# Separate scratch areas for constant masks, chained x requests, and z units between the transposes of a conv/S5 block

## The edit

There are four parts. The constant masks get areas of their own in a scratch tile in place of one shared buffer, and GpSimd makes all index ramps before VectorE's compares. The request of x tile 1 waits until tile 0 has landed, and that of tile 2 until tile 1 has. Two units of filler in place of one run before `ameta`, and one more runs after it and before the bias broadcast and the convolution. The z units of the convolution branch, which ran after all transposes of the convolution output, now run between them: after the transposes of block b come the four z units of block b-1.

```diff
@@ -334,10 +334,22 @@
         WUs = [[dsrc() for _ in range(4)] for _ in range(2)]
 
 
-        io = SMP.ap.rearrange("p a b -> p (a b)")[:, 0:256]
-        S.op("pool", lambda e: e.iota(io[:, 0:240], [[1, 240]], base=0, channel_multiplier=-1,
-                                      allow_small_or_imprecise_dtypes=True), w=(SMPb,))
-        ts(IDP.ap, io[:, 0:240], 0.0, None, ALU.is_equal, r=(SMPb,), w=(IDPb,))
+        IOS = T("ios", [128, 1024], F32, D0 + 94208)
+        ioff = [0]
+
+        def scratch(n):
+            o = ioff[0]
+            ioff[0] += n
+            assert ioff[0] <= 1024
+            return IOS.ap[:, o:o + n], IOS.buf(4 * o, 4 * o + 4 * n)
+
+        def iota(ap, pat, base, cm, b):
+            S.op("pool", lambda e: e.iota(ap, pat, base=base, channel_multiplier=cm,
+                                          allow_small_or_imprecise_dtypes=True), w=(b,))
+
+        io0, io0b = scratch(240)
+        iota(io0, [[1, 240]], 0, -1, io0b)
+        ts(IDP.ap, io0, 0.0, None, ALU.is_equal, r=(io0b,), w=(IDPb,))
         seq = list(range(6)) + ["m"] + list(range(6, NTILE))
         NSEQ = len(seq)
 
@@ -363,8 +375,8 @@
         ev_x = {0: load_x(0)}
         for c in range(4):
             load_wu(0, c)
-        ev_x[1] = load_x(1)
-        ev_x[2] = load_x(2, (ev_x[0],))
+        ev_x[1] = load_x(1, (ev_x[0],))
+        ev_x[2] = load_x(2, (ev_x[1],))
         dma("sp", PRM.ap, prm_d, dsrc(), w=(PRMb,))
         for n in range(4):
             mm(ps[n], ON1.ap, G1R.ap[:, n * 512:(n + 1) * 512], True, True, r=(ON1b, G1Rb), w=(PB[n],), signal=True)
@@ -449,36 +461,39 @@
         assert D0 + 94208 + 3584 + 512 <= TOP
 
         def consts():
-            def iota(ap, pat, base, cm, b, dt_ok=True):
-                S.op("pool", lambda e: e.iota(ap, pat, base=base, channel_multiplier=cm,
-                                              allow_small_or_imprecise_dtypes=True), w=(b,))
-
+            va, vab = scratch(128)
+            vb, vbb = scratch(16)
+            v16, v16b = scratch(16)
+            v8, v8b = scratch(8)
+            vp, vpb = scratch(1)
+            vs = [scratch(128) for _ in range(3)]
+            w1, w1b = scratch(128)
+            w2, w2b = scratch(16)
+            iota(va, [[1, 128]], 0, -1, vab)
+            iota(vb, [[-1, 16]], -112, 1, vbb)
+            iota(v16.bitcast(I32), [[-1, 16]], 16, 1, v16b)
+            iota(v8.bitcast(I32), [[-1, 8]], 8, 1, v8b)
+            iota(vp, [[0, 1]], 0, 1, vpb)
+            for par in range(2):
+                iota(vs[par][0], [[1, 8], [0, 16]], 8 * par, -1, vs[par][1])
+            iota(vs[2][0], [[1, 16], [0, 8]], 0, -1, vs[2][1])
             iota(IOT.ap, [[1, NCH]], 0, 0, IOTb)
             iota(JJ.ap[:, 0:8], [[-1, 8]], 7, 0, JJb)
             iota(JJ.ap[:, 8:16], [[1, 8]], 1, 0, JJb)
             S.op("pool", lambda e: e.memset(HPI.ap, PI / 2.0), w=(HPIb,))
-            v = io[:, 0:128]
-            iota(v, [[1, 128]], 0, -1, SMPb)
-            v2 = io[:, 128:256]
-            ts(v2, v, 64.0, None, ALU.is_equal, r=(SMPb,), w=(SMPb,))
-            stt(PERM.ap, v, -64.0, v2, ALU.is_equal, ALU.subtract, r=(SMPb,), w=(PERMb,))
-            iota(io[:, 0:16], [[-1, 16]], -112, 1, SMPb)
-            ts(MK7.ap, io[:, 0:16], 0.0, None, ALU.is_equal, r=(SMPb,), w=(MK7b,))
-            for n, dst, db in ((16, MK16, MK16b), (8, MK8, MK8b)):
-                vi = io[:, 0:n].bitcast(I32)
-                iota(vi, [[-1, n]], n, 1, SMPb)
-                ts(vi, vi, n - 1, None, ALU.bitwise_and, r=(SMPb,), w=(SMPb,))
-                cp("dve", io[:, 64:64 + n], vi, r=(SMPb,), w=(SMPb,))
-                ts(dst.ap, io[:, 64:64 + n], 0.0, None, ALU.is_equal, r=(SMPb,), w=(db,))
+            ts(w1, va, 64.0, None, ALU.is_equal, r=(vab,), w=(w1b,))
+            ts(MK7.ap, vb, 0.0, None, ALU.is_equal, r=(vbb,), w=(MK7b,))
+            stt(PERM.ap, va, -64.0, w1, ALU.is_equal, ALU.subtract, r=(vab, w1b), w=(PERMb,))
+            ts(vp, vp, 64.0, None, ALU.is_lt, r=(vpb,), w=(vpb,))
+            for n, vi, vib, dst, db in ((16, v16, v16b, MK16, MK16b), (8, v8, v8b, MK8, MK8b)):
+                ts(vi.bitcast(I32), vi.bitcast(I32), n - 1, None, ALU.bitwise_and, r=(vib,), w=(vib,))
+                cp("dve", w2[:, 0:n], vi.bitcast(I32), r=(vib,), w=(w2b,))
+                ts(dst.ap, w2[:, 0:n], 0.0, None, ALU.is_equal, r=(w2b,), w=(db,))
+            ts(SGN.ap, vp, 2.0, -1.0, ALU.mult, ALU.add, r=(vpb,), w=(SGNb,))
             ts(MK8H.ap, MK8.ap, 0.5, None, ALU.mult, r=(MK8b,), w=(MK8Hb,))
-            iota(io[:, 0:1], [[0, 1]], 0, 1, SMPb)
-            ts(io[:, 0:1], io[:, 0:1], 64.0, None, ALU.is_lt, r=(SMPb,), w=(SMPb,))
-            ts(SGN.ap, io[:, 0:1], 2.0, -1.0, ALU.mult, ALU.add, r=(SMPb,), w=(SGNb,))
             for par in range(2):
-                iota(v, [[1, 8], [0, 16]], 8 * par, -1, SMPb)
-                ts(SEL8.ap[:, par, :], v[0:16, :], 0.0, None, ALU.is_equal, r=(SMPb,), a=(SEL8b,))
-            iota(v, [[1, 16], [0, 8]], 0, -1, SMPb)
-            ts(SEL16.ap, v[0:16, :], 0.0, None, ALU.is_equal, r=(SMPb,), w=(SEL16b,))
+                ts(SEL8.ap[:, par, :], vs[par][0][0:16, :], 0.0, None, ALU.is_equal, r=(vs[par][1],), a=(SEL8b,))
+            ts(SEL16.ap, vs[2][0][0:16, :], 0.0, None, ALU.is_equal, r=(vs[2][1],), w=(SEL16b,))
 
         def params():
             P = PRM.ap
@@ -1175,8 +1190,9 @@
             for _ in range(n):
                 next(gen, None)
 
+        fillg(2)
+        ameta()
         fillg(1)
-        ameta()
         dma("sp", DWB.ap, dw_b.partition_broadcast(128), dsrc(), w=(DWBb,))
         build_wc(1, 0)
         build_wc(1, 1)
@@ -1235,16 +1251,6 @@
                    signal=(t == 7))
             return pT, bk
 
-        for b in range(8):
-            hs = [yc_tr(b, h) for h in range(2)]
-            for h, (pT, bk) in enumerate(hs):
-                act(YC.ap[:, b, h * 1024:(h + 1) * 1024], pT, AF.Silu, bias=PRM.ap[:, PR_LNB + b:PR_LNB + b + 1],
-                    scale=PRM.ap[:, PR_LNG + b:PR_LNG + b + 1], r=(PB[bk], PRMb),
-                    w=(YCB[b][2 * h], YCB[b][2 * h + 1]))
-            fillg(1)
-        for _ in gen:
-            pass
-
 
         GR = [T(f"gr{i}", [128, 2048], BF16, D0 + 57344 + 4096 * i) for i in range(4)]
         GRb = [t.buf() for t in GR]
@@ -1280,23 +1286,37 @@
             dma("pool", MW[s].ap, src, MWs[s], w=(MWb[s],))
             return s
 
-        def zc_phase():
-            for i in range(8, 16):
-                for n in range(4):
-                    z_unit(i, n, YC, YCB)
-                if i < 10:
-                    load_z(i + 4)
-                elif 12 <= i < 14:
-                    load_z(i + 2)
-                if i >= 11 and len(w4) < 2:
-                    j = len(w4)
-                    w4.append([load_gw(16 + j), load_gw(32 + j), load_mw(wcv_d[j]), load_mw(wss_d[j])])
-
         w4 = []
-        zc_phase()
-        while len(w4) < 2:
+
+        def load_w4():
             j = len(w4)
             w4.append([load_gw(16 + j), load_gw(32 + j), load_mw(wcv_d[j]), load_mw(wss_d[j])])
+
+        def zc_m(i):
+            for n in range(4):
+                z_unit(i, n, YC, YCB)
+            if i < 10:
+                load_z(i + 4)
+            elif 12 <= i < 14:
+                load_z(i + 2)
+            if i >= 11 and len(w4) < 2:
+                load_w4()
+
+        for b in range(8):
+            hs = [yc_tr(b, h) for h in range(2)]
+            for h, (pT, bk) in enumerate(hs):
+                act(YC.ap[:, b, h * 1024:(h + 1) * 1024], pT, AF.Silu, bias=PRM.ap[:, PR_LNB + b:PR_LNB + b + 1],
+                    scale=PRM.ap[:, PR_LNG + b:PR_LNG + b + 1], r=(PB[bk], PRMb),
+                    w=(YCB[b][2 * h], YCB[b][2 * h + 1]))
+            fillg(1)
+            if b > 0:
+                zc_m(7 + b)
+        for _ in gen:
+            pass
+        zc_m(15)
+
+        while len(w4) < 2:
+            load_w4()
 
         def pmm(w_, wb_, src, srcB, n, bk):
             for k in range(8):
```

## What the kernel has to compute

```python
xn = _rmsnorm(h, norm_g)
proj = jnp.einsum("bld,de->ble", xn, w_in)              # single combined projection
v_c, g_c, z_c, u_s, z_s, gl_c, gl_s = _split_columns(proj)
y_c = _conformer_conv(v_c, g_c, z_c, dw_w, dw_b, ln_g, ln_b)  # GLU, conv of width 31, LayerNorm, silu, * silu(z_c)
y_s = _s5_scan(u_s, lam_re, lam_im, log_step, b_re, b_im, c_re, c_im, d_skip)
y_s = jax.nn.gelu(y_s)
y_s = y_s * jax.nn.sigmoid(jnp.einsum("ble,ef->blf", y_s, w_glu) + b_glu)
y_s = y_s * jax.nn.silu(z_s)
gate_c = jax.nn.sigmoid(gl_c + b_gate[:D_MODEL])
gate_s = jax.nn.sigmoid(gl_s + b_gate[D_MODEL:])
merged = (gate_c * jnp.einsum("ble,ed->bld", y_c, w_conv)
          + gate_s * jnp.einsum("ble,ed->bld", y_s, w_ssm))
h = h + jnp.einsum("bld,de->ble", merged, w_out)
out = _rmsnorm(h, final_g)
```

## Where the time went without the edit

| what | value |
|---|---|
| profiled execution, time | 1696.1 us |
| profiled execution, span of the slowest core | 1694.5 us |
| spans of the 8 cores | 1686.1 to 1694.5 us |
| mean granted TensorE clock, by core | 0.995 to 0.998 |
| TensorE busy | 1649.5 us (97%) |
| VectorE busy | 728.1 us (43%) |
| ScalarE busy | 513.7 us (30%) |
| GpSimd busy | 60.5 us (4%) |

### One profiled run, no edit

The page is one execution under the profiler, slowest core; times in us unless marked ns, Lnnn a source line. Parts: engine busy times, 40 slices in busy tenths (PEclk is TensorE's granted clock), DMA queues, the critical chain, the costliest instruction groups (busy, mean ns, idle before and its releaser), DMA issues.

```text
span 1694.5 us, 22937 instructions; the slowest of 8 cores (1686.1 to 1694.5 us)
## 1 busy us (share of the span) xinstructions
PE 1649.5 (97%) x8974; PEld 799.3 (47%) x8974; DVE 728.1 (43%) x1116; ACT 513.7 (30%) x739; POOL 60.5 (4%) x129
## 2 busy tenths in 40 slices
PE   5999999999999999999999999999999999999998
PEld 3544555555554444455554444444444444444443
DVE  4672788788830003375724311111111337543333
ACT  4753677777731110013321611111111000021111
POOL 1000000000000001000000000000000000000000
PEclk9999999999999999999999999999999999999999
DMA  9813122323257224992141303022221435454443
GB/s 227 227 63 50 47 67 58 81 57 78 54 113 137 50 38 55 116 113 48 27 92 31 57 13 63 1 38 38 38 38 38 139 116 182 162 184 149 149 150 124
DMA packets 33468, 148.58 MB, mean 88 GB/s; under 512 B 3969, under 2 KB 7169, under 8 KB 24193
## 3 DMA queue, kind: packets, MB, share of 16 engines
q0 software_dynamic: 13456, 58.20, 22.4%
q1 hardware_dynamic: 19906, 88.91, 15.1%
HBM read 178.03 MB, written 40.89 MB: 129 GB/s over the span
## 4 chain that ended last, share of the span: by engine, by line
PE 91%; ACT 4%; DMA 4%; issue 1%; DVE 1%; POOL 0%; DVEq 0%; ACTq 0%; SPq 0%; POOLq 0%
PE ps L257 89%; PE ps L260 2%; DMA wu<-wu 2%; ACT cs L229 1%; DMA dwb<-dw_b 1%; DMA xt<-x 1%; ACT L229 1%; ACT yc L229 0%; ACT wv L229 0%; ACT gst L229 0%; DVE xs L245 0%; ACT tt L229 0%; ACT xs L231 0%; DVE h L245 0%; POOL wu L263 0%
## 5 line engine op out<-in xcount | busy, mean ns | idle before, releaser
L257 PE MATMUL ps<-xm,wr 128*128 128x512 bf16 x1280 | 296.1, 379 | 1.6 <-ACT gst L229 1.6
L257 PE MATMUL ps<-wb,xm 128*128 128x512 bf16 x1024 | 226.6, 382 | 0.0
L257 PE MATMUL ps<-xm,zr 128*128 128x512 bf16 x1024 | 223.0, 379 | 0.0
L257 PE MATMUL ps<-wo,m 128*128 128x512 bf16 x1024 | 221.2, 379 | 0.0
L257 PEld LDWEIGHTS ps<-xm,wr 128*128 128x128 bf16 x1280 | 119.8, 98 | 129.5 <-issue 4.9
L257 PE MATMUL ps<-xm,gr 128*128 128x512 bf16 x768 | 169.7, 379 | 0.0
L257 PEld LDWEIGHTS ps<-wo,m 128*128 128x128 bf16 x1024 | 100.2, 98 | 120.8
L257 PEld LDWEIGHTS ps<-wb,xm 128*128 128x128 bf16 x1024 | 100.1, 99 | 120.2 <-issue 5.2
L257 PEld LDWEIGHTS ps<-xm,zr 128*128 128x128 bf16 x1024 | 99.7, 98 | 118.2
L231 ACT ACTIVATE jk<-h 128x2048 bf16<-128x2048 f32 (+1 forms) x19 | 31.2, 1641 | 324.8 <-DVE h L245 324.8
L257 PE MATMUL ps<-wu,xm 128*128 128x512 bf16 x512 | 116.8, 386 | 8.1 <-DMA wu<-wu 4.6
(11 more groups left out here) (168 smaller groups left out, 1722.5 us busy)
## 6 DMA issues: line engine op xcount, KB each, us to landing
xt<-x SPq DMA_DIRECT2D x16, 1024.0 KB, 8.5
x<-x SPq DMA_DIRECT2D x16, 1024.0 KB, 6.9
out<-h SPq DMA_DIRECT2D x15, 1024.0 KB, 4.7
wr<-wm POOLq DMA_DIRECT2D x20, 512.0 KB, 7.8
gscr<-gst SPq DMA_DIRECT2D x20, 512.0 KB, 7.5
gr<-gscr SPq DMA_DIRECT2D x20, 512.0 KB, 3.4
wob<-wo POOLq DMA_DIRECT2D x8, 1024.0 KB, 24.1
zr<-wm POOLq DMA_DIRECT2D x16, 512.0 KB, 6.1
```

The costliest lines, as they stand in the source:

```text
L257: return S.op("pe", lambda e: e.matmul(out_, lhsT, rhs, start=start, stop=stop), r, w, signal=signal)
```

## Measured

The edit hardly moved the run time (-0.3%).

The change makes the kernel faster by a little: the ratio of its time to the time before is 0.997, with a 95% interval of 0.9957 to 0.9984, which is 5.1 us of 1695. The medians of all 8 runs on each side are 1689.74 and 1695.87 us; runs in which the cores of a die were disturbed are in these medians and not in the ratio. The predicted direction and size class hold, but the forecast of 1685 us promised twice the gain, and the measured time lies inside the range of 1677 to 1697 us.

A forecast was written before the change was run, and what follows sets the result against it. The prediction took TensorE to bound the kernel, busy for 1649.5 of 1694.5 us. From 1695 us it took 9.2 us for three waits in the middle and 1 us for the start, giving 1685 us, range 1677 to 1697.

The forecast's parts named there:

- The bound: Whole kernel: TensorE is busy for 1649.5 of 1694.5 us, so only its idle time, 45 us, can be won.
- The eight waits for ScalarE's evictions: Middle, transposes of the convolution output: their waits for ScalarE, 4.0 us in eight, disappear behind z units.
- The prediction's way to the other side: Starved first projections add some 11 us, new z weight waits 10 us, against 9.2 gained: about 1707 us; chance of slower 0.02.
- The mask wait and the convolution's wait: Middle: waits for the meta mask (2.1 us) and the additions behind the convolution (3.1 us) go, covered by one unit.
- The start: First projections: weights gain perhaps 4 us from one-by-one x requests, x tiles lose; counted as 1 us of gain.
- The strongest counter-case that the prediction named: Start: chained x requests starve a tile's first projections, adding an arrival of some 11 us, none made up; chance of slower 0.02.
- The mask areas: Start: separate areas should end the first transpose's 10.4 us wait for the reciprocal, which is mostly not on the path.

## Review

### Why the prediction was right in its class and wrong in its size

The main cause of the measured gain is the weave of the z units between the transposes of the convolution output. Before the change, eight groups of these transposes each waited for ScalarE to empty a PSUM bank. With the weave alone the kernel took 0.9964 of the time before (0.9951 to 0.9976), and the stretch from the last convolution matmul to the last z matmul shrank by 5.3 us, the same as under the whole change. All the rest of the change together gave back about as much as it won: the chained x requests cost some 2.5 us, two units of filler (16 matmuls each, some 3.5 us) moved ahead of the convolution won 1.3 us, and the new mask areas won nothing that shows. The moved units were not run by themselves; their share is what is left of that stretch.

**The bound was right.** The prediction said that TensorE bounds the kernel and that only its idle time can be won. The gain is 5.1 us, and it is found in the stretches with waits; the output stage, which the change does not touch, takes 607.8 us on the median core before and after. Two readings beside it were off. Of the 45 us of idle time, 18.6 lie before 32.37 us (TensorE is busy for 13.81 us up to there), which is not most of it. And part of what was won had been booked as busy time, as the next two paragraphs show.

**The eight waits for ScalarE's evictions: right, and too small.** The prediction counted the 4.0 us of the wait row, and 5.3 us were won. A wait row counts the time in which TensorE has nothing in it. Here the groups were 1.095 us apart in place of 0.445 us, so each cost 0.65 us where the row showed 0.49 to 0.55. The rest was booked as busy: a group that stands alone is shown with 0.61 us. That this is the group before draining is how we read it; no row shows it by itself. The Trainium skill, on the page "Trainium Kernel Development and Optimization", section "Performance Expectations", says that matmul busy time is a bad metric for how close a kernel is to roofline, because matmuls are pipelined; these rows agree, with 0.16 us of booked busy time lost in most of the groups. The prediction's way to the other side had 10 us of new waits for z weights; none appeared.

**The mask wait and the convolution's wait: the step that failed most.** The prediction added 2.1 us for the mask and 3.1 us for the additions behind the convolution, and let one unit of filler cover both. Of these 5.2 us, 1.3 us were won. The two waits lie in one interval, from the request of the bias broadcast (the load that brings the convolution's bias to all partitions) to its landing 20 us later (19.9 us before, 20.0 us after, on the slowest cores). As the second wait ends with that landing, an end of the first one only lengthens it, unless the interval gets more work than it loses. The request must itself follow the mask products, because the broadcast overwrites their source. The change put one unit ahead of the mask products, which moved the request later by as much, and one behind it. So the interval got one unit more (3.5 us), and lost the 2.1 us of wait and, on the slowest core, about 1.7 us of slow matmuls behind it: before the change the 16 matmuls of the unit right behind the mask wait took 5.30 us there and on three other cores, and 3.62 us on the remaining four. The work up to the additions stayed about as long as it was, and the wait for them did not go: it was 3.1 us before and 3.7 us after on the slowest core, 2.5 and 3.1 us on the median core. What was won is about the mask wait less this longer wait, 2.1 - 0.6 = 1.5 us; the slow stretches were as many as before, behind one wait or the other. With the request and the mask products moved one unit ahead, the order otherwise kept, that wait vanished, the stretch from the u projection to the end of the convolution shrank by 4.5 us, and the kernel took 0.9936 of the time before (0.9917 to 0.9955). So one of the two units had been put on the wrong side of the request.

**The start: the mechanism was right, the sign of the balance was wrong.** The prediction saw that the DMA engines are full until 75 us, so that what the weights gain the x tiles lose, and counted 1 us of gain. It was a loss of 2.6 us: the u projection ended at 173.2 us against 170.6 (this end moves by 1.0 to 1.4 us between executions of the same start). The chained requests brought the weights of the first projection in at 25.0 us rather than 32.2 us, but x tiles 1, 2 and 5 landed 4 to 6 us later, and each projection needs its own tile, in order; on the median core TensorE's waits for tiles after the first rose from 1.4 to 11.5 us, while its wait for weights, 4.2 us, vanished and its wait for the first tile fell from 10.4 to 6.6 us. With the two requests put back and all else kept, the start ended at 170.7 us and the kernel took 0.9955 of the time before, against 0.997 with them. With the chain alone, in the kernel before, the time rose by 0.14% (0.03 to 0.24%). The strongest counter-case that the prediction named, x tiles starved by the chain, is thus what happened; it did not add the whole 11 us of an arrival, all of it unrecovered, but about 2.5 us, since the weights came 7 us sooner (the prediction had guessed 4 us). The Trainium skill, on the page "DMA: Bandwidth & Descriptors", section "Issuing engines are not separate DMA queues", says that transfers of all issuing engines run on the same 16 DMA engines and interleave; the landings here agree, the weights of one queue gaining 7 us as the x tiles of the other lost 4 to 6.

**The mask areas: judged right.** The prediction called the 10.4 us of waiting for the first reciprocal mostly off the path. With the mask areas but without the chain, the first transposes started 3.7 us sooner, and the first projection still waited for weights until 32.66 us; the start ended at 170.7 us, against 170.6 us before.

**The sum.** Predicted: -1 - 5.2 - 4.0 = -10.2 us. Measured, by where the last matmuls of the stages end: +2.6 - 1.3 - 5.3 = -4.0 us, beside 5.1 us by the timed ratio. The evictions gave 1.3 us more than counted; the waits around the bias broadcast gave 3.9 us less, and the start came out 3.6 us worse. Half the gain was lost in adding two waits that end with one DMA, and in taking the earlier weights as a gain.

### What to carry to other kernels

Before adding up waits, follow each to the event that really ends it: two waits between the same DMA's request and landing are one, and filler helps only if it stands behind the request. When the DMA engines are full, chaining requests moves bandwidth from one consumer to another and the consumer that loses needs slack in its next few items, not only in the first; here the x tiles had none. Short waits that recur between small groups on TensorE can be worth more than their row says (here 5.3 us for 4.0), and independent long units between the groups removed all of it here. A wait row names what released the engine last, so the same wait can change its row from one kernel to the next: compare the instruction that waited, and not the row.

### What the runs showed of the hardware

- A wait of 0.49 us between groups of 8 transposes cost 0.65 us; a group alone is booked with 0.61 us of busy time, groups in a row start every 0.445 us.
- A broadcast of 0.5 MB took 20 us to land while the convolution weights' and output weights' transfers held 94% of the DMA time in the 45 us around it, and where the filler stood made little difference (19.9 us before, 20.0 us after the change, 18.9 us with the request one unit sooner, on the slowest cores; 18.1, 19.3 and 18.9 us on the median core).
- Waits of 2 to 4 us of TensorE were followed by a lower granted clock on some or most cores, and so cost more than themselves: behind the mask wait of 2.1 us on four of the eight cores before the change, behind the wait for the additions on three of eight before it and on seven of eight after it. These windows of the changed kernel's slowest core (window; its length; busy us and instructions of PE, PEld, DVE, ACT, POOL; granted clock, DMA share, GB/s) have the wait of 3.7 us in the second of them:

```profile
715.00:725.00 10.00, 9.05 (x71) 5.14 (x69) 3.32 (x2) 1.14 (x2) 1.59 (x3) 1.00 1.00 123
725.00:735.00 10.00, 6.97 (x42) 4.07 (x44) 8.03 (x8) 1.04 (x2) 0.00 (x0) 0.83 0.98 112
```

With the bias broadcast requested one unit sooner there is no wait and no fall:

```profile
720.00:730.00 10.00, 9.95 (x77) 5.75 (x77) 7.03 (x8) 1.84 (x3) 0.52 (x1) 1.00 0.99 118
```

A clock of 0.83 over 10 us is 1.2 GHz in part of them and 2.4 GHz in the rest. This fits that run's gain of 4.5 us where the wait alone was 3.1 us on the median core. On the changed kernel's slowest core the same was seen at the start behind a wait of 2.99 us for a tile: 16 transposes then took 1.86 us in place of 1.05, at a granted clock of 0.50 over 62 to 66 us.
